# A triangular inverse by repeated squaring: power and accumulation products of a step joined into one wide matmul

## The diff under test

Each step keeps the power B and the running inverse X side by side in one tile BX, so that one matmul with 128 moving columns yields both B^2 and BX; the transposed power has a tile of its own and its square goes to the other bank. X is then increased by the product. There are six steps instead of five (the first one stands for the former addition of the identity), the last one without squaring; X starts as the identity, and both mixers copy X out at the end.

```diff
--- before.py
+++ after.py
@@ -838,36 +838,36 @@
                 NL = Lf.ap()
             else:
                 NL, BBx, Xx, idn = nLt, BB, X, identb
-            b0 = BBx[0]
-            p.cp(b0[:, 0:2, :], NL)
+            BX = BBx[0].ap().re("p (a b) c -> p a b c", a=2)
+            BTt = BBx[1][:, 0:2, :]
+            p.cp(BX[:, :, 0, :], NL)
+            p.cp(BX[:, :, 1, :], identP.ap())
             yield
             pbv = v3(PB, 4)
             for tl in range(2):
                 for hp in range(2):
                     p.tr(pbv[rows(hp), tl, :], NL[rows(hp), tl, :], idn[rows(hp), rows(hp)])
-            p.cp(b0[:, 2:4, :], pbv[:, 0:2, :], eng="act")
-            yield
-            p.tt(Xx.ap(), identP.ap(), NL, OP.add)
-            yield
-            for k in range(1, 6):
-                prev, cur = BBx[(k - 1) % 2], BBx[k % 2]
+            p.cp(BTt, pbv[:, 0:2, :], eng="act")
+            yield
+            pbx = pbv.re("p (a b) c -> p a b c", a=2)
+            puv = v3(PU, 2)
+            for k in range(6):
+                last = (k == 5)
                 for tl in range(2):
                     for hp in range(2):
                         r = rows(hp)
-                        p.mm(pbv[r, tl, :], prev[r, 2 + tl, :], prev[r, tl, :])
-                        p.mm(pbv[r, 2 + tl, :], prev[r, tl, :], prev[r, 2 + tl, :])
-                p.cp(cur.ap(), pbv, eng="act")
+                        if not last:
+                            p.mm(pbx[r, tl, :, :], BTt[r, tl, :], BX[r, tl, :, :])
+                            p.mm(puv[r, tl, :], BX[r, tl, 0, :], BTt[r, tl, :])
+                        else:
+                            p.mm(pbx[r, tl, 1, :], BTt[r, tl, :], BX[r, tl, 1, :])
+                if not last:
+                    p.cp(BX[:, :, 0, :], pbx[:, :, 0, :], eng="act")
+                    p.cp(BTt, puv, eng="act")
+                p.tt(BX[:, :, 1, :], BX[:, :, 1, :], pbx[:, :, 1, :], OP.add)
                 yield
-                puv = v3(PU, 2)
-                for tl in range(2):
-                    for hp in range(2):
-                        r = rows(hp)
-                        p.mm(puv[r, tl, :], cur[r, 2 + tl, :], Xx[r, tl, :])
-                p.tt(Xx.ap(), Xx.ap(), puv, OP.add)
-                yield
-            if scalar:
-                p.cp(X.ap(), Xx.ap(), eng="act")
-                yield
+            p.cp(X.ap(), BX[:, :, 1, :], eng="act")
+            yield
             pov = v3(PO, 2)
             for tl in range(2):
                 for hp in range(2):
```

## The computation

```python
def gdn_mix(q, k, v, g, beta, s0):
    ...
    low = jnp.where(strict, jnp.einsum('nbhid,nbhjd->nbhij', kb, k) * decay, 0.0)
    tmat = low + jnp.eye(c, dtype=low.dtype)
    rhs = jnp.concatenate([vb, kb * jnp.exp(gc)[..., None]], axis=-1)
    sol = lax.linalg.triangular_solve(tmat, rhs, left_side=True, lower=True, unit_diagonal=True)
    u, w = sol[..., :HEAD_DIM], sol[..., HEAD_DIM:]
...
def rwkv7_mix(r, log_w, k, v, kk, a, s0):
    def step(s, inp):
        r_t, lw_t, k_t, v_t, kk_t, a_t = inp
        s = (s * jnp.exp(lw_t)[:, :, None, :]
             - jnp.einsum('bhvi,bhi->bhv', s, kk_t)[..., None] * (kk_t * a_t)[:, :, None, :]
             + v_t[..., None] * k_t[:, :, None, :])
        return s, jnp.einsum('bhvk,bhk->bhv', s, r_t)
```

## Baseline

| | |
|---|---|
| time, median of 3 (lowest, highest) | 14566.01 us (14559.01, 14596.28) |
| profiled execution: its time, its span | 14568.85 us, 14567.0 us |
| PE busy (share of the span) | 6833.9 us (47%) |
| PE weight loads | 5145.6 us (35%) |
| VectorE (DVE) | 6194.2 us (43%) |
| ScalarE (ACT) | 4658.1 us (32%) |
| GpSimd (POOL) | 843.5 us (6%) |

### Its profile

One profiled execution on the slowest core, in us unless ns is written; L12 is line 12 of the kernel. 1 busy time (PEld: TensorE's weight loads), 2 busy tenths in 40 slices (PEclk: granted clock), 3 DMA queues, 4 the chain that ended last, 5 costly groups with the idle time before them and its releaser, 6 DMA issues.

```text
span 14567.0 us, 239095 instructions; the slowest of 8 cores (14523.4 to 14567.0 us)
## 1 busy us (share of the span) xinstructions
PE 6833.9 (47%) x74096; PEld 5145.6 (35%) x74096; DVE 6194.2 (43%) x20560; ACT 4658.1 (32%) x15245; POOL 843.5 (6%) x1071
## 2 busy tenths in 40 slices
PE   3444444446344444444634444444463444444446
PEld 2333333332233333333323333333332333333333
DVE  3444444443344444444334444444433444444443
ACT  2333333330233333333023333333302333333330
POOL 0000000000000000000000000000000000000000
PEclk6555555555555555555555555555555555555555
DMA  2000000001200000000120000000012000000000
GB/s 37 4 7 7 7 7 7 7 3 20 37 4 7 7 7 7 7 7 3 21 36 4 7 7 7 7 7 7 3 20 36 4 7 7 7 7 7 7 3 22
DMA packets 223094, 153.68 MB, mean 11 GB/s; under 512 B 182644, under 2 KB 188344, under 8 KB 221784
## 3 DMA queue, kind: packets, MB, share of 16 engines
q1 hardware_dynamic: 201048, 99.38, 2.8%
q0 software_dynamic: 20800, 39.00, 1.8%
HBM read 129.31 MB, written 48.42 MB: 12 GB/s over the span
## 4 chain that ended last, share of the span: by engine, by line
PE 36%; DVE 20%; ACT 17%; issue 15%; DMA 7%; POOL 2%; DVEq 1%; ACTq 1%; SPq 0%; POOLq 0%
PE PJ L179 15%; PE PT_A L179 7%; DVE RAW L202 6%; PE PX_A L179 5%; ACT RAW L199 5%; PE PT_B L179 3%; PE PX_B L179 3%; ACT wA_t L199 3%; PE PA_B L179 3%; ACT RAW L223 3%; POOL RAW L202 2%; ACT kA_BBf L223 2%; DMA convw<-gdn_conv_w 1%; DVE kA_amat L202 1%; DVE wA_cv L219 1%
## 5 line engine op out<-in xcount | busy, mean ns | idle before, releaser
L179 PE MATMUL PJ<-hT,Win 128*128 128x128 bf16 (+3 forms) x16864 | 1633.1, 269 | 838.7 <-ACT wA_xp L199 343.9
L179 PEld LDWEIGHTS PJ<-hT,Win 128*128 128x128 bf16 (+2 forms) x16864 | 1389.8, 124 | 1089.1 <-issue 1046.6
L199 ACT ACTIVATE RAW<-RAW 128x128 f32<-128x128 f32 (+3 forms) x2952 | 1003.0, 346 | 1186.7 <-DVE RAW L202 499.5
L202 DVE TENSOR_TENSOR RAW<-RAW 128x256 f32<-128x256 f32 (+5 forms) x2400 | 969.7, 408 | 889.2 <-ACT RAW L199 637.0
L202 POOL TENSOR_TENSOR RAW<-RAW 128x256 f32<-128x256 f32 x512 | 374.4, 731 | 10708.2 <-DVE RAW L202 10527.4
L179 PE MATMUL PX_B<-RAW 64*64 64x64 bf16 (+1 forms) x3744 | 437.3, 275 | 697.3 <-ACT RAW L223 252.9
L179 PE MATMUL PT_A<-kA_BBf 64*64 64x64 f32 x10240 | 716.5, 312 | 97.3 <-ACT kA_BBf L223 97.2
L223 ACT COPY kA_BBf<-PT_A 128x256 f32<-128x256 f32 (+1 forms) x768 | 272.2, 354 | 1331.4 <-PE PT_A L179 1058.1
L179 PEld LDWEIGHTS PT_A<-kA_BBf 64*64 64x64 f32 x10240 | 647.8, 216 | 119.3 <-issue 119.1
L179 PE MATMUL PX_A<-kA_Xf,kA_BBf 64*64 64x64 f32 x5120 | 438.0, 317 | 497.5 <-ACT kA_BBf L223 361.5
L179 PE MATMUL PJ<-RAW,bones 128*128 128x128 f32 x1024 | 305.1, 454 | 780.2 <-DVE RAW L202 410.2
(11 more groups left out here) (389 smaller groups left out, 15786.8 us busy)
## 6 DMA issues: line engine op xcount, KB each, us to landing
xbuf<-xt SPq DMA_DIRECT2D x48, 512.0 KB, 2.6
xt<-xbuf SPq DMA_DIRECT2D x48, 512.0 KB, 3.4
Win<-w_in POOLq DMA_DIRECT2D x4, 2304.0 KB, 34.6
Win<-w_in POOLq DMA_DIRECT2D x4, 2080.0 KB, 48.2
Win<-w_in POOLq DMA_DIRECT2D x4, 2064.0 KB, 19.3
Wout<-w_out POOLq DMA_DIRECT2D x4, 2048.0 KB, 31.6
xt<-x_prompt SPq DMA_DIRECT2D x16, 512.0 KB, 3.5
y_p<-xn SPq DMA_DIRECT2D x16, 512.0 KB, 2.9
```

Source lines behind the costliest of these rows:

```text
L179: self.op("pe", lambda e: e.matmul(out.a, lhsT.a, rhs.a, start=start, stop=stop, **kw), reads, [out])
L199: self.op(eng, lambda e: e.activation(out.a, in_.a, func, **kw), reads, writes)
L202: self.op(eng, lambda e: e.tensor_tensor(out.a, a.a, b.a, op), [a, b], [out])
```

## Expected

The inversion's own chain of dependences was taken as the bound; 2 x 1.3 + 2 x 2.4 = 7.4 us per tile, 470 us over 64 tiles, with unsized hiding effects both ways, led to 15050 us, range 14620 to 15450.

## Measured

Slower: a run takes 4.2% more time than it did.

The changed kernel takes 15179.9 us (median of 8 runs, 15169.39 to 15199.73), the one before 14563.24 us in the same comparison: 1.0422 times as long, with an interval of 1.0411 to 1.0434. That is 617 us more, or 9.6 us for each of the 64 sequence tiles (16 tiles, 4 layers). The forecast was 15050 us.

The account below looks back on a forecast made before the run.

Parts of the forecast that it names:

- The inversion is bound by its chain: Inversion, 128 times in f32 (GDN) and 128 in bf16 (RWKV): bound by its dependences, an f32 step's period being 2.36 us.
- Columns are paid, not instructions: Matmuls of a step: moved columns stay equal though 16 of 60 matmuls per inversion go; about 0.1 us saved per step.
- The 0.3 us per product of 128 columns: Cost per instruction of a 128-column f32 product, taken from elsewhere in the kernel: about 0.3 us.
- The add joins the chain: Each step: the add follows the first copy and precedes the next matmuls, adding a 0.1 us handoff and 0.29 us.
- GDN's own terms: f32 step: 2.36 us before, about 0.1 saved, copy shrinking to 0.27, handoff about 0.1 and add 0.29 joining; about 2.45 us.
- An f32 inversion costs 1.3 us more, a bf16 inversion 2.4 us: Per inversion: longer steps, plus a wider last step in f32 and a new copy of X in bf16.
- four wide products: Last step of an inversion: said to grow from four narrow to four wide products, within the 1.3 us per f32 inversion.
- The copy of X, which the prediction put there: End of the RWKV inversion: a new copy of X, counted within the about 2.4 us more per bf16 inversion.
- Hiding less of the partner's work adds some: Interleaving of the streams: half the yields per step hide less of the partner stream's work; adds some, no size given.
- hiding part of RWKV's loss takes some off: Interleaving of the streams: part of RWKV's loss is hidden by the other stream; takes some off, no size given.
- The overestimate of the chain: Inversions of one tile: 2 x 1.3 + 2 x 2.4 = 7.4 us more, over 64 tiles 470 us.
- The other side: Wide products cost no more than narrow ones and RWKV's chain has slack: 1.5 us less per f32 inversion; faster 0.15.

## Review

### Why the prediction was right, and which terms were off

The forecast was slower, 15050 us with a range of 14620 to 15450; it came out at 15180 us, 617 us over the kernel before. Two causes of the loss are shown, and the larger is the one that the forecast named but did not size. **Fewer turns for the partner stream cost about half of it** (a turn is one piece of emission, up to a `yield`): ten turns less per tile, all of them taken out of inversions. Giving them back to the changed kernel, with every instruction the same, made it 297 us faster (14882.7 us); taking as many out of the kernel before, again with the same instructions, made that 351 us slower (14919.3 us). **The add that now stands behind the copy on each step's chain is the second:** with the powers and X in banks and tiles of their own, so that the two run side by side, the changed kernel took 15037.7 us, 142 us less. With both undone it took 14750.2 us. The last 182 us lie in inversions that are still longer than before, by 0.69 us in GDN and 0.77 us in RWKV on the mean: 2 x (0.69 + 0.77) = 2.9 us of the 3.1 us by which a tile is still longer, 187 us over 64 tiles by estimate. The parts are read from the trace, and no run took them singly: GDN's first step, which now carries X too (3.24 us for 2.88 up to the first copy of a power, 46 us over 128 inversions by estimate); its other steps (2.53 us for 2.44 on the mean, 0.09 x 4 x 128 = 46 us by estimate), most likely from the order of the f32 matmuls in that run; and the end of RWKV's inversion (2.82 us for 2.18 from its last copy of a power on, 82 us by estimate). RWKV's new copy of X, left out alone, gave 16 to 35 us, which is not clear of the noise.

Point by point:

- *The inversion is bound by its chain, not by a busy engine.* Right. After the change TensorE has 8% fewer matmul instructions, no engine is over 46% busy, and the time grew. The page "Perfetto Trace Analysis" of the Trainium skill, section "Roofline", says that a kernel with low matmul and low HBM use is bound by latency; the trace agrees, with HBM at 12 GB/s over the span before and TensorE at 47%.
- *Columns are paid, not instructions, so fusing saves only about 0.1 us of matmul time per step.* The direction was right, the size a little too kind: against the kernel before it saved nothing. 24 instructions of 64 columns took 1.57 us, and 8 of 128 with 8 of 64, the same 1536 columns, took 1.57 us; in bf16 768 columns took 0.52 us and 0.53 us. At a granted clock of 0.50 (1.2 GHz) in the inversion, f32 instructions on one quarter of the array start 0.107 us apart at 64 columns and 0.213 us at 128. The page "TensorE: Matmul & The Clock Gate" of the Trainium skill, section "Back-to-back issue gap", gives for the lower clock a spacing in proportion to the columns; the trace agrees with the proportion. The 0.3 us per product of 128 columns that the prediction took from four in 1.19 us holds the start and the end of the group as well; their starts are 0.21 us apart. Columns do not settle it alone, though: with the wide product split and six narrow instructions emitted in a row to one quarter, the same 1536 columns took 1.79 us. Against that order the fused form is 0.22 us shorter.
- *The add joins the chain: a GDN step from 2.36 to about 2.45 us, an RWKV step from 1.33 to about 1.7 us.* The mechanism was right: TensorE's idle time before the wide product is put down to the add, the add's to the copy. The sizes were 2.55 us and 1.53 us at the median. GDN's own terms come to 2.55 us and not to 2.45: 2.36 less 0.10 for the matmuls and 0.10 for the smaller copy, plus 0.10 for the handoff and 0.29 for the add. That the right sum meets the measurement is luck: the matmuls saved nothing, and instead the wait between the last link and the next matmul fell from 0.25 to 0.15 us, which the prediction did not price. For RWKV the same terms give 1.62 us even without a saving in the matmuls; the prediction does not say how it came to 1.7.
- *An f32 inversion costs 1.3 us more, a bf16 inversion 2.4 us.* Both too high: 0.86 and 1.24 us on the mean. In GDN the last step was charged with four wide products, but the diff leaves it four narrow ones, and its end grew only from 3.16 to 3.23 us on the mean. It is the first step that grew, since it carries X too: from the opening copy to the first copy of a power it is 3.24 us for 2.88. In RWKV the steps were overcharged, with 0.37 us each against 0.11 on the mean (1.43 to 1.54), and 0.85 of the 1.24 us lie behind its last copy of a power (3.03 us for 2.18). The copy of X, which the prediction put there, is only part of that: without it 2.72 us are left. By the trace, the last product waits 0.17 us longer for an add, and in the first block of each tile the turn of X's copy lets an exponential of GDN ahead of RWKV's next copy on ScalarE.
- *Hiding less of the partner's work adds some, hiding part of RWKV's loss takes some off.* This is the step that failed in size: the two were treated as if they cancelled. Measured alone, the missing turns cost 297 to 351 us, or 5.4 to 5.6 us per tile outside the inversions. Of RWKV's loss nothing was seen to be hidden: with the turns given back, a tile grew by 5.2 us, as much as its inversions did. The overestimate of the chain (7.4 us per tile, measured 4.2) covered most of the missing turns, so the total was closer than its parts, and that is luck.
- *The other side, 14375 us if wide products cost no more than narrow ones.* Its first condition did not hold: an instruction twice as wide kept its quarter twice as long (0.213 us for 0.107), and the add joined the chain.

### What to carry to other kernels

Where streams are interleaved at the time of emission, the pieces into which a latency-bound chain is cut are the slots in which the partner's work is hidden: shortening a chain in pieces but not in time exposes work elsewhere, and slots put back outside the chain are worth nothing. A slot at the end of a chain can even cost, when the partner's piece in it gets ahead of the chain's next operation on an engine that both use. Before fusing two small products, count their columns, and see whether two readers that ran side by side will share a tile or a bank and so stand in a row.

### What the runs showed of the hardware that was not expected

The same 24 f32 matmul instructions of 64x64 took 1.57 us when at most four in a row went to one quarter of the array, and 1.79 us when six did, with the same operand sizes; no run varied that order alone. The single records fit it: with four in a row the second quarter's first instruction starts 0.01 us after the first quarter's, with six in a row 0.25 us after it, and by the starts the second quarter works alone at the end. The fused form, with half of its instructions twice as wide and four in a row, took 1.57 us too.

The matmuls of two quarters do not start in the order in which the program emits them. In the fused step the first wide products of both quarters start at 898.06 and 898.07 us, ahead of the first quarter's narrow product at 898.51, which is emitted between them. (Two wide instructions of one quarter are at least 0.21 us apart, so these two are of different quarters.) What is said ahead of the diff, that each engine executes in the order of emission, does not hold for these starts.

ScalarE's two copies of 128x128 in the fused step start 0.16 us apart (899.82 and 899.98 us), although each is 0.27 us long, so both are done after 0.43 us, for 0.37 us of the wide copy; the chain did not feel even that, since the add ends later.
